# Expert items: token rows by indirect DMA through DRAM in place of one-hot matmuls

### What does this kernel compute?

```python
def moe_swiglu(h, w_router, w_gate, w_up, w_down):
    logits = (hf @ w_router).astype(jnp.float32)          # hf: (256, 1024)
    top_v, top_i = lax.top_k(logits, TOP_K)               # TOP_K = 2 of 8
    gates = jax.nn.softmax(top_v, axis=-1)
    comb = jnp.sum(jax.nn.one_hot(top_i, N_EXPERTS) * gates[..., None], axis=1)
    for e in range(N_EXPERTS):                            # w_gate, w_up: 1024 x 3584, w_down: 3584 x 1024
        y = y + comb[:, e:e + 1] * swiglu(hf, w_gate[e], w_up[e], w_down[e])

# layer 1: h = h + moe_swiglu(rmsnorm(h, norm_ffn_o), ...); then the final rmsnorm
```

### Which lines change?

The normalised token rows are written once to a DRAM tensor (xn_rows). For each later item a pair of small matmuls gives the numbers of its tokens, VectorE copies them to integers, and GpSimd starts an indirect DMA that brings the 128 rows of 4 KB to xg_rows, from which TensorE turns them. Only the first item still gathers with matmuls, now four on unsplit float32 in place of eight on the two parts. The outputs of an item, weighted by ScalarE and VectorE (one half each), go by DMA to a second DRAM tensor (y_rows); while the last item runs, four indirect DMAs add each token's up to two rows to h. Only the last item still scatters with matmuls. Both halves of the last down block now follow each other without the transposes between, and the splits of units 1 and 2 at the border come after the copies of the turned rows.

```diff
-        xn_hi = sb("xn_hi", [P, TT, D], F32R)
-        xn_lo = sb("xn_lo", [P, TT, D], F32R)
+        xn = sb("xn", [P, TT, D])
+        xg_rows = sb("xg_rows", [P, D])
+        y_out = sb("y_out", [P, D])
...
+        xn_rows = nc.dram_tensor("xn_rows", (SEQ, D), F32).ap()
+        y_rows = nc.dram_tensor("y_rows", (MAX_ITEMS * P - P, D), F32).ap()
...
+            pool.memset(y_out[:, :], 0.0).then_inc(zero_set, 1)
+            pool.wait_ge(zero_set, 1)
+            for b in [0] + list(range(EXPERTS, MAX_ITEMS - 1)):
+                pool.dma_start(y_rows[b * P:(b + 1) * P, :], y_out[:, :]).then_inc(zero_rows_in if b else y_rows_in, 16)
+            for t in range(TT):
+                pool.wait_ge(xn_set, t + 1)
+                pool.dma_start(xn_rows[t * P:(t + 1) * P, :], xn[:, t, :]).then_inc(xn_rows_in, 16)
+
+            def fetch_rows():
+
+                pool.indirect_dma_start(xg_rows[:, :], None, xn_rows, bass.IndirectOffsetOnAxis(ap=row_no[:, 0:1], axis=0)).then_inc(rows_in, 16)
+
+            pool.wait_ge(xn_rows_in, 16 * TT)
+            pool.wait_ge(row_no_set, 1)
+            fetch_rows()
+            pool.wait_ge(zero_rows_in, 16 * OVERFLOWS)
+            pool.wait_ge(tab_ready, 1)
+            n_items = pool.value_load(item_tab[0:1, MAX_ITEMS:MAX_ITEMS + 1], min_val=EXPERTS, max_val=MAX_ITEMS - 1)
+            with pool.Fori(1, n_items) as i:
+                pool.wait_ge(y_set, 2 * i)
+                pool.wait_ge(row_no_set, i + 1)
+                pool.dma_start(y_rows[bass.ds(i * P, P), :], y_out[:, :]).then_inc(y_rows_in, 16)
+                fetch_rows()
+                pool.wait_ge(y_rows_in, (i + 1) * 16)
+            pool.wait_ge(token_rows_set, 1)
+            for w in range(2):
+                for t in range(TT):
+                    if w == 1:
+                        pool.wait_ge(h_rows_in[t][0], 16)
+                    pool.indirect_dma_start(h[:, t, :], None, y_rows, bass.IndirectOffsetOnAxis(ap=token_rows[:, t, w:w + 1], axis=0),
+                                            compute_op=ALU.add).then_inc(h_rows_in[t][w], 16)
+            pool.wait_ge(rows_in, n_items * 16)
...
+            def weighted(i):
+
+                act.wait_ge(gate_col_set, i + 1)
+                act.wait_ge(w_used, item_base(i + 1))
+                act.wait_ge(zero_rows_in, 16 * OVERFLOWS)
+                act.wait_ge(y_rows_in, (i + 1) * 16)
+                act.activation(y_out[:, 0:BLK], bank[3][:, :], ACT.Copy, scale=gate_col[:, 0:1]).then_inc(y_set, 1)
...
-                for c in range(2):
-                    act.wait_ge(gathered, 2 * i + (c + 1))
-                    act.activation(xg_tok[c], bank[5 + c][:, :], ACT.Copy).then_inc(xg_copied, 1)
-                if not first:
-                    split_item(i, range(1, 3))
+                else:
+                    for c in range(2):
+                        act.wait_ge(gathered, c + 1)
+                        act.activation(xg_tok[c], bank[5 + c][:, :], ACT.Copy).then_inc(xg_copied, 1)
                 for b in range(2):
...
+                    split_item(i, range(1, 4))
+                    weighted(i - 1)
                     split_item(i, range(4, 6))
...
-            def xn_rest(t):
-                dve.wait_ge(xn_hi_set, t + 1)
-                dve.scalar_tensor_tensor(out=xn_lo[:, t, :], in0=h[:, t, :], scalar=sums[:, 6, t:t + 1], in1=xn_hi[:, t, :].bitcast(F32),
-                                         op0=ALU.mult, op1=ALU.subtract).then_inc(xn_lo_set, 1)
...
-            def add_item(i):
-
-                wait(dve, h_added, 4 * i)
+            def weighted(i):
+
+                dve.wait_ge(gate_col_set, i + 1)
+                dve.wait_ge(w_used, item_base(i + 1))
+                dve.wait_ge(zero_rows_in, 16 * OVERFLOWS)
+                dve.wait_ge(y_rows_in, (i + 1) * 16)
+                dve.tensor_scalar(y_out[:, BLK:D], bank[4][:, :], gate_col[:, 0:1], None, ALU.mult).then_inc(y_set, 1)
+
+            def name_rows(i):
+
+                dve.wait_ge(rows_named, i)
+                dve.tensor_copy(row_no[:, :], bank[5][:, 0:1]).then_inc(row_no_set, 1)
...
                 if not first:
                     split_item(i, range(0, 1))
                     turned_lo(i - 1, STEPS - 1)
-                    split_item(i, range(1, 3))
                 for b in range(2):
                     dve.wait_ge(xg_hi_set, 2 * i + (b + 1))
                     for k in range(4 * b, 4 * b + 4):
@@ -884,19 +964,17 @@
                                                         in1=xg_hi[:, k, :].bitcast(F32), op0=ALU.mult, op1=ALU.subtract)
                     last.then_inc(xg_lo_set, 1)
                 if not first:
-                    split_item(i, range(3, 4))
-                    weighted_lo(i - 1)
+                    split_item(i, range(1, 4))
+                    weighted(i - 1)
                     split_item(i, range(4, 6))
...
-                if not first:
-                    add_item(i - 1)
...
-            def gather(i, first=False):
-
-                pe.wait_ge(pick_ready, i + 1)
+            def gather():
+
+                pe.wait_ge(pick_ready, 1)
                 for c in range(2):
                     for t in range(TT):
-                        if first and c == 0:
-                            pe.wait_ge(xn_hi_set, t + 1)
-                        pe.matmul(bank[5 + c][:, :], pick[:, t, :], xn_hi[:, t, c * BLK:(c + 1) * BLK], start=t == 0, stop=False)
-                        if first and c == 0:
-                            pe.wait_ge(xn_lo_set, t + 1)
-                        last = pe.matmul(bank[5 + c][:, :], pick[:, t, :], xn_lo[:, t, c * BLK:(c + 1) * BLK], start=False, stop=t == TT - 1)
+                        if c == 0:
+                            pe.wait_ge(xn_set, t + 1)
+                        last = pe.matmul(bank[5 + c][:, :], pick[:, t, :].bitcast(F32), xn[:, t, c * BLK:(c + 1) * BLK], start=t == 0, stop=t == TT - 1)
                     last.then_inc(gathered, 1)
 
-            def turn_gathered(i):
+            def turn_gathered(rows, ready):
 
                 for c in range(2):
-                    pe.wait_ge(xg_copied, 2 * i + (c + 1))
+                    ready(c)
                     for k in range(4):
-                        last = pe.transpose(bank[5 + c][:, k * P:(k + 1) * P], xg_tok[c][:, k * P:(k + 1) * P], ident)
+                        last = pe.transpose(bank[5 + c][:, k * P:(k + 1) * P], rows[c][:, k * P:(k + 1) * P], ident)
                     last.then_inc(xg_turned, 1)
...
+            def last_down(i):
+
+                for q in range(2):
+                    pe.wait_ge(lo_split, item_base(i) + (ITEM_UNITS - 2 + q + 1))
+                    b_hi, b_lo = weights(ring_slot(TRUNK_UNITS + ITEM_UNITS - 2 + q), 2, D)
+                    for a, bs in ((hT_hi, (b_hi, b_lo)), (hT_lo, (b_hi,))):
+                        if q == 0:
+                            pe.wait_ge(ht_lo if a is hT_lo else ht_hi, (i + 1) * STEPS)
+                        for f in range(2):
+                            for c in range(2):
+                                for b in bs:
+                                    last = pe.matmul(bank[3 + c][:, :], a[:, 0, (2 * q + f) * P:(2 * q + f + 1) * P],
+                                                     b[:, f, c * BLK:(c + 1) * BLK], start=False, stop=q == 1 and f == 1 and a is hT_lo)
+                    last.then_inc(w_used, 1)
+
+            def name_rows(i):
+
+                pe.wait_ge(pick_ready, i + 1)
+                for t in range(TT):
+                    last = pe.matmul(bank[5][:, 0:2], pick[:, t, :], token_no[:, t, :], start=t == 0, stop=t == TT - 1)
+                last.then_inc(rows_named, 1)
 
             def item(i, first):
                 if first:
-                    gather(i, first)
-                    turn_gathered(i)
+                    gather()
+                    turn_gathered(xg_tok, lambda c: pe.wait_ge(xg_copied, c + 1))
                 else:
 
                     pe.wait_ge(gated_done, i * STEPS)
                     item_turn()
-                    gather(i)
-                    pe.wait_ge(ht_lo, i * STEPS)
-                    item_down(i - 1, ITEM_UNITS - 2, False, True, between=lambda: turn_gathered(i))
+                    pe.wait_ge(rows_in, i * 16)
+                    turn_gathered([xg_rows[:, c * BLK:(c + 1) * BLK] for c in range(2)], lambda c: None)
+                    last_down(i - 1)
                 wait(pe, silu_done, i * STEPS)
                 first_gate(i)
-                if not first:
-                    scatter(i - 1)
                 wait(pe, gated_done, i * STEPS)
                 item_columns(i, 2, bank[1])
...
                 pe.wait_ge(gated_done, i * STEPS + 1)
-                wait(pe, h_added, 4 * i)
                 item_turn()
                 item_columns(i, 6, bank[1])
                 pe.wait_ge(ht_lo, i * STEPS + 1)
+                wait(pe, y_set, 2 * i)
                 item_down(i, 8, True, False)
...
```

(123 more changed lines are left out.)

### What did one profiled run look like?

One profiled execution on the slowest core, in us unless ns is written; L12 is line 12 of the kernel. 1 busy time (PEld: TensorE's weight loads), 2 busy tenths in 40 slices (PEclk: granted clock), 3 DMA queues, 4 the chain that ended last, 5 costly groups with the idle time before them and its releaser, 6 DMA issues.

```text
span 1424.4 us, 18098 instructions
## 1 busy us (share of the span) xinstructions
PE 1386.9 (97%) x6353; PEld 1145.9 (80%) x6353; DVE 1119.8 (79%) x956; ACT 934.9 (66%) x863; POOL 1.5 (0%) x7
## 2 busy tenths in 40 slices
PE   7999999999889999999999999999999999999997
PEld 6888888888678887888888788788878878887885
DVE  4655444579677889888888988888898888889885
ACT  5653444559566777677677767767676776768673
POOL 0000000000000000000000000000000000000000
PEclk9999999999879999999999999999999999999999
DMA  8535555250167898999999899989999998999992
GB/s 315 200 143 202 196 202 193 106 190 1 76 241 268 342 371 331 355 375 354 351 355 370 332 358 370 343 348 364 373 338 350 375 347 335 376 363 344 346 366 95
DMA packets 58208, 415.32 MB, mean 292 GB/s; under 512 B 6465, under 2 KB 6721, under 8 KB 8130
## 3 DMA queue, kind: packets, MB, share of 16 engines
q1 hardware_dynamic: 57600, 413.08, 76.0%
q10 hardware_dynamic: 578, 1.84, 0.4%
HBM read 413.84 MB, written 1.05 MB: 291 GB/s over the span
## 4 chain that ended last, share of the span: by engine, by line
PE 90%; issue 3%; DVE 3%; ACT 3%; DMA 0%; DVEq 0%; SPq 0%; ACTq 0%
PE bank L951 26%; PE bank L949 26%; PE bank L950 26%; PE bank L1193 3%; PE bank L967 3%; PE bank L1292 2%; ACT w_hi L292 1%; DVE xT_lo L882 1%; DVE w_lo L573 1%; DVE xT_lo L864 1%; PE bank L1318 1%; PE bank L1306 1%; PE bank L1321 1%; PE bank L1309 0%; DMA h<-x_in_dram 0%
## 5 line engine op out<-in xcount | busy, mean ns | idle before, releaser
L919 DVE TENSOR_TENSOR w_lo<-raw,w_hi 128x2048 fp32r<-128x2048 f32 x192 | 428.2, 2285 | 35.6 <-ACT w_hi L532 35.6
L949 PE MATMUL bank<-w_hi,xT_hi 128*128 128x512 f32 (+1 forms) x1148 | 450.3, 392 | 0.0
L951 PE MATMUL bank<-w_hi,xT_lo 128*128 128x512 f32 (+1 forms) x1148 | 444.7, 387 | 0.0
L950 PE MATMUL bank<-w_lo,xT_hi 128*128 128x512 f32 (+1 forms) x1148 | 443.5, 386 | 0.0
L573 DVE TENSOR_TENSOR w_lo<-raw,w_hi 128x2048 fp32r<-128x2048 f32 x144 | 322.8, 2286 | 36.2 <-ACT w_hi L292 36.2
L532 ACT ACTIVATE w_hi<-raw 128x2048 fp32r<-128x2048 f32 x192 | 349.9, 1917 | 0.0
L292 ACT ACTIVATE w_hi<-raw 128x2048 fp32r<-128x2048 f32 x144 | 269.2, 1933 | 19.9 <-PE bank L951 11.6
L951 PEld LDWEIGHTS bank<-w_hi,xT_lo 128*128 128x128 f32 x1148 | 215.6, 188 | 44.9
L950 PEld LDWEIGHTS bank<-w_lo,xT_hi 128*128 128x128 f32 x1148 | 216.0, 188 | 41.9
L949 PEld LDWEIGHTS bank<-w_hi,xT_hi 128*128 128x128 f32 x1148 | 215.7, 188 | 41.4
L949 PE MATMUL bank<-w_hi,hT_hi 128*128 128x512 f32 x528 | 206.1, 390 | 0.0
(11 more groups left out here) (208 smaller groups left out, 938.4 us busy)
## 6 DMA issues: line engine op xcount, KB each, us to landing
raw<-experts_dram SPq DMA_DIRECT2D x336, 1024.0 KB, 6.9
raw<-trunk_dram SPq DMA_DIRECT2D x55, 1024.0 KB, 4.9
h<-x_in_dram SPq DMA_DIRECT2D x2, 512.0 KB, 4.6
out_dram<-raw SPq DMA_DIRECT2D x4, 256.0 KB, 2.1
raw<-bands_dram ACTq DMA_DIRECT2D x1, 768.0 KB, 9.7
raw<-w_spatial_dram ACTq DMA_DIRECT2D x1, 512.0 KB, 3.8
raw<-norm_final_dram SPq DMA_DIRECT2D x1, 512.0 KB, 3.4
raw<-w_pool_dram ACTq DMA_DIRECT2D x1, 256.0 KB, 9.2
```

The lines of the kernel that those rows point to most:

```text
L919: dve.tensor_tensor(w_lo[:, s, :], raw_at(m % RING), w_hi[:, s, :].bitcast(F32), ALU.subtract).then_inc(lo_split, 1)
L949: pe.matmul(dst, a_hi, b_hi, start=first, stop=False)
L950: pe.matmul(dst, a_hi, b_lo, start=False, stop=False)
L951: return pe.matmul(dst, a_lo, b_hi, start=False, stop=last)
```

### How fast was the old version?

| what | before |
|---|---|
| measured time, median of 3 | 1425.25 us (1425.16 to 1427.28) |
| span of the profiled execution | 1424.4 us |
| TensorE busy | 1386.9 us, 97% |
| VectorE busy | 1119.8 us, 79% |
| ScalarE busy | 934.9 us, 66% |
| GpSimd busy | 1.5 us |
| HBM read, written | 413.84 MB, 1.05 MB; 291 GB/s over the span |
| chain that ended last | 90% on TensorE |
| DMA of one expert unit, issue to landing | 1024 KB, 6.9 us median, x336 |

### What was predicted before the run?

TensorE was taken to bound the expert items: 1425.3 - 31.6 + 2 + 1 = about 1397 us, with a few microseconds lost to DMA. Predicted 1400 us, range 1391 to 1412.

### Faster or slower?

New time over old: 0.9826, so faster.

The kernel takes 1400.45 us after the change (median of 4, 1399.8 to 1404.91) against 1425.91 us before in the same runs: 25.5 us less, ratio 0.9826 with a 95% interval of 0.9814 to 0.9838. That is faster, and inside the forecast range. The profiled execution is the slowest of the four, 1404.91 us, with a span of 1403.3 us. From the turning of h behind the first output projection to its turning behind the convolution it takes 326.3 us; the kernel before takes 323.5 us and the other profiled kernels 323.3 to 324.7 us. The difference of about 3 us stands in three groups of TensorE's work around 380 us, at a granted clock of 0.61 to 0.71.

What follows compares the result with a forecast made beforehand.

Steps and rivals of the forecast that it cites:

- TensorE's time at the item borders: Expert items: TensorE is the bound, busy 123.4 of 124 us; work removed at seven borders saves 31.6 us in all.
- the gather: At each of seven borders: removing these matmuls takes 1.94 us off TensorE.
- the scatter with its wait: At each of seven borders: removing it and the wait for the rest part takes 2.58 us off TensorE.
- the matmuls that name the rows: In each item: two small matmuls added on TensorE, about 0.3 us, 2 us in all.
- an old item for 123 us: Expert items before the change: 560 matmuls take 123 us; with about 4.3 us less, 119 us.
- 45.1 MB: DMA per item: 44.0 MB of weights and 1.05 MB of rows in 119 us, 379 GB/s on average.
- The upper bound of 394 GB/s: DMA stream in the items: 374 GB/s at a DMA share of 0.95 gives 394 GB/s at most.
- the DMA stream in the items: Weights and rows in the expert items: DMA can eat into the gain, a few microseconds lost, mainly in the last item.
- the accumulation into h: Last item: adds 2 MB to the DMA stream, where the few microseconds lost mainly fall.
- The first gather on unsplit float32: First item: may cost a microsecond or two more than its eight split matmuls; 1 us in the sum.
- The 3 us that the forecast added: Whole kernel: a few microseconds lost to DMA, mainly in the last item, between about 1397 us and the predicted 1400 us.

### Why was the prediction right in its time and wrong in where the loss lay?

**The main cause: TensorE's time at the item borders, right.** The prediction took TensorE as the bound of the expert items and counted the gather (1.94 us) and the scatter with its wait (2.58 us) of each of seven borders, less 0.3 us for the matmuls that name the rows, as gain: 4.2 to 4.3 us per item. The main cause of the measured 25.5 us is this time on TensorE. The period of an item fell from 123.8 to 119.2 us, 4.56 us, and 7 x 4.56 = 31.9 us. With the scatter and the additions to h put back by matmuls and VectorE, the rows still fetched by indirect DMA, the kernel took 1420.1 us in place of 1400.5 us, and an item 122.0 us; so the scatter is worth 2.8 us per item, and the gather less the matmuls that name the rows 1.8 us. The forecast's two sizes were a little off: the scatter cost 2.77 us of a border (14.72 us with it, 11.95 us without) and not 2.58, and outside the border an item grew by about 0.14 us (107.14 to 107.28 us) where 0.3 us was reckoned for those small matmuls. TensorE was busy in 120.00 of 120 us of an item after the change, so nothing but its own stream could make an item shorter. The prediction also took an old item for 123 us, from a count of matmuls in a window; from gather to gather it took 123.8 us, and less 4.3 us that is 119.5 us, against the 119.2 us measured.

The Trainium skill, page "DMA: Bandwidth & Descriptors", section "Bandwidth" (Measured, and Where 436 GB/s comes from), puts about 358 GB/s on the HBM side of a core's transfers, its share when both cores of a pair stream, and gives 425 GB/s as measured for one large transfer with the pair's other core idle. By the first figure 45.1 MB would need 126 us per item, an estimate from that page, and the change would have gained nothing. This kernel ran on one core, and its trace agrees with the second: 377 GB/s over 120 us, and 425 GB/s in the stretch from 1345 to 1365 us. The kernel before already ran at 374 GB/s from 1261 to 1278 us. The upper bound of 394 GB/s that the prediction worked out from this, by its DMA share of 0.95, was too low: from 1285 to 1305 us the kernel after moved 421 GB/s.

**Where the loss was expected: wrong.** The prediction came to 1397 us by TensorE alone and gave a few microseconds more to the DMA stream in the items, above all to the accumulation into h in the last one. With the row traffic of the items cut to single rows, and the accumulation left out whole, the kernel took 1400.1 us, the same, and the last item with the tail took 137.7 in place of 137.8 us. Weights did land late 17 times, for 13.1 us of ScalarE's waiting in all, but the buffers ahead of TensorE absorbed it.

**What took its place: the zero writes, not foreseen.** The change fills four blocks of y_rows with zeros, 2.1 MB, at 25 us, in the middle of the first layer's weight loads. The prediction had no term for them. From 20 to 40 us the DMA share rose from 0.86 to 1.01, a weight unit landed 12.41 us after its issue, TensorE's busy time in the stretch from 40 to 60 us fell from 19.07 to 17.18 us while it waited, and its granted clock there from 1.00 to 0.83, the lower level of 1.2 GHz in part of it. The first layer finished its output projection 6.1 us later. With these writes moved to 334 us, where no weights move, the kernel took 1395.4 us, 5.0 us less. The 3 us that the forecast added for a cost that does not exist nearly met these 5 us: that 1400 us was hit so closely is in part luck, two errors that cancel.

**The first gather on unsplit float32: about right.** The prediction put a microsecond or two on it and one in the sum. The chain before shows eight matmuls of 0.43 us and then the first gate block at 426.12 us, 5.75 us after the gather's start; after the change it is this:

```profile
428.91 6.68 PE bank L1399 x8
...
437.29 0.50 PE bank L1346
```

That is 8.4 us from start to gate block, 2.6 us more. In the kernel with the zero writes moved it was 6.8 us, 1.1 us more; there the gather itself took 5.13 us, and the granted clock was 0.85 from 423 to 425 us, so it rose within the gather. In the kernel after, four matmuls (eight records in the trace) took 6.68 us at a granted clock of 0.55, 1.67 us each, 3.9 times the 0.43 us of a split one at 0.50 before. The Trainium skill, page "FP8 and Floating Point Precision", section "TensorE Precision Notes", says that true FP32 takes four passes through the array; the trace agrees, with 3.9 times.

The books close: 31.9 us gained in the items, less 5.0 us for the zero writes and 1.1 to 2.6 us for the first gather, is 24.3 to 25.8 us; 25.5 us were measured. With the zero writes moved, 31.9 - 1.1 = 30.8 us were to be gained, and the kernel was 30.9 us below the one before in the same runs (1426.29 and 1395.42 us).

### What carries over to other kernels?

Where TensorE is busy without a gap, matmuls that only move rows cost their full time, and GpSimd's indirect DMA did the same work here for nothing. Two conditions held here: the fetch was started 75 us before its rows were turned and landed within 9.9 us, and the weight ring absorbed landings that were up to 3.1 us late. What the change would give without either was not tried. Preparations such as zero fills are better placed in a stretch in which the DMA engines rest: look for one in the page before placing them, and count every transfer of a change against the stretch in which it is issued, not only those in the loop that the change is about. A total that comes out right is no proof of its terms: compare stretch by stretch.

### What did the runs show of the hardware that was not expected?

An item's weight stream with rows ran at 377 GB/s over 120 us, and one stretch of 20 us at 425 GB/s, above the 374 GB/s that looked like the stream's pace before. One indirect fetch of 128 rows of 4 KB kept GpSimd for 2.7 us and landed 8.8 us after its issue (median) inside this stream; an accumulating one into h landed after 12.0 us:

```profile
xg_rows<-xn_rows,rows_i POOLq DMA_INDIRECT x8, 8.8
h<-y_rows,rows_i POOLq DMA_INDIRECT x4, 12.0
```

Neither made TensorE wait. A burst of 2.1 MB in the first layer, where the raw weights have only three buffers, cost 5.0 us, while 9.4 MB of row traffic in the items, with six buffers, cost nothing that the medians show (1400.45 and 1400.13 us). Whether the number of buffers or the density of the burst makes the difference was not tested.
